# A decoder kernel on eight cores: gathers of expert rows that leave out one to four lanes

**Profile.** The page is one execution under the profiler, slowest core; times in us unless marked ns, Lnnn a source line. Parts: engine busy times, 40 slices in busy tenths (PEclk is TensorE's granted clock), DMA queues, the critical chain, the costliest instruction groups (busy, mean ns, idle before and its releaser), DMA issues.

```text
span 864.9 us, 8138 instructions; the slowest of 8 cores (848.7 to 864.9 us)
## 1 busy us (share of the span) xinstructions
PE 572.7 (66%) x2824; PEld 314.2 (36%) x2824; DVE 503.1 (58%) x1351; ACT 104.3 (12%) x224; POOL 370.6 (43%) x413
## 2 busy tenths in 40 slices
PE   7999999359769778766776766654235488504233
PEld 5988958226335444222222222221002156301000
DVE  2997537187665586447774487544654422557434
ACT  3332211030100010000100001000100122210000
POOL 2100001435646656555666556455564300256650
PEclk9999999669889989998889899899555679955555
DMA  8998337949999999999999999999999899799995
GB/s 289 332 337 288 113 115 253 321 120 313 321 304 288 329 323 334 330 312 316 324 325 318 327 326 323 317 337 328 329 296 331 271 352 318 230 361 298 326 330 193
DMA packets 65640, 257.20 MB, mean 297 GB/s; under 512 B 7312, under 2 KB 7456, under 8 KB 60608
## 3 DMA queue, kind: packets, MB, share of 16 engines
q0 software_dynamic: 55648, 202.02, 71.5%
q1 hardware_dynamic: 9952, 54.66, 18.5%
HBM read 256.52 MB, written 0.13 MB: 297 GB/s over the span
## 4 chain that ended last, share of the span: by engine, by line
DMA 43%; PE 25%; DVE 15%; issue 9%; POOL 5%; ACT 1%; another core or an unknown queue 1%; SPq 1%; POOLq 0%; DVEq 0%
DMA v_rows<-v_dram,expert 23%; DMA u_rows<-u_dram,expert 18%; PE ps L736 7%; PE ps L430 3%; POOL v_rows L385 3%; DVE u_rows L1378 3%; PE ps L443 3%; POOL u_rows L385 2%; PE ps L740 2%; DMA raw<-stream_dram 2%; DVE tmp L1109 2%; PE ps L501 1%; PE ps L685 1%; DVE lo L275 1%
## 5 line engine op out<-in xcount | busy, mean ns | idle before, releaser
L1378 DVE SCALAR_TENSOR_TENSOR u_rows<-u_rows,ps 128x1024 f32<-128x1024 f32 x192 | 232.4, 1220 | 217.7 <-DMA u_rows<-u_dram,expert 166.9
L736 PE MATMUL ps<-v_rows,weight 128*128 128x512 f32 x512 | 271.5, 680 | 122.7 <-DVE weight L1391 56.3
L385 POOL DMA_INDIRECT u_rows<-u_dram,expert x192 | 180.9, 942 | 221.1 <-DVE expert L1348 134.8
L385 POOL DMA_INDIRECT v_rows<-v_dram,expert x192 | 180.6, 941 | 185.3 <-PE ps L736 104.1
L736 PEld LDWEIGHTS ps<-v_rows,weight 128*128 128x128 f32 x512 | 104.7, 216 | 282.3 <-issue 183.7
L740 PE MATMUL ps<-v_rows,weight 128*32 128x256 f32 x512 | 63.3, 601 | 130.1 <-DVE weight L1391 46.8
L740 PEld LDWEIGHTS ps<-v_rows,weight 128*32 128x32 f32 x512 | 14.7, 139 | 177.9 <-DMA v_rows<-v_dram,expert 102.0
L976 ACT ACTIVATE gelu<-dot 128x2 f32<-128x2 f32 x96 | 19.4, 203 | 468.4 <-DVE u_rows L1378 344.1
L430 PE MATMUL ps<-xT_t,raw 128*128 128x160 f32 (+1 forms) x288 | 42.9, 309 | 0.0
L430 PEld LDWEIGHTS ps<-xT_t,raw 128*128 128x128 f32 x288 | 41.1, 190 | 1.2 <-issue 0.2
L1391 DVE TENSOR_SCALAR weight<-ident,gelu,gate 128x128 f32<-128x128 f32 x128 | 39.3, 357 | 0.0
(11 more groups left out here) (293 smaller groups left out, 600.8 us busy)
## 6 DMA issues: line engine op xcount, KB each, us to landing
raw<-stream_dram SPq DMA_DIRECT2D x45, 1024.0 KB, 18.3
u_rows<-u_dram,expert POOLq DMA_INDIRECT x192
v_rows<-v_dram,expert POOLq DMA_INDIRECT x192
ln_par<-ln_dram SPq DMA_DIRECT2D x4, 512.0 KB, 12.8
keys_t<-keys_dram SPq DMA_DIRECT2D x2, 1024.0 KB, 11.7
xT_t<-xT_dram SPq DMA_DIRECT2D x4, 256.0 KB, 7.1
raw<-stream_dram SPq DMA_DIRECT2D x2, 512.0 KB, 6.4
ln_par_b<-ln_b_dram SPq DMA_DIRECT2D x4, 256.0 KB, 15.3
```

Of the source, the lines that this page charges most:

```text
L385: pool.indirect_dma_start(to[:, n % ROWS, :], None, table, bass.IndirectOffsetOnAxis(ap=B.expert[:, u, k:k + 1], axis=0)).then_inc(arrived ...
L736: last = pe.matmul(acc[:, f], B.weight[:, n % ROWS, :], row[:, f], start=first, stop=end, skip_group_check=True)
L1378: dve.scalar_tensor_tensor(r, r, 1.0, h, ALU.mult, ALU.mult, accum_out=B.dot[:, u, k:k + 1]).then_inc(dots, 1)
```

**Timings so far.**

| what | value |
|---|---|
| time, median of 3 runs | 875.93 us |
| the profiled execution: own time, span of its slowest core (3) | 867.05 us, 864.9 us |
| DMA: bytes, mean rate over the span | 257.20 MB, 297 GB/s |
| of them the queue of the gathers | 202.02 MB, 71.5% of 16 engines' span |
| TensorE, VectorE, GpSimd busy | 66%, 58%, 43% |
| median span, cores 0 to 3 and 4 to 7 | 862.7 us, 853.2 us |

**Computes.**

```python
def _peer(h, w_pq, sub_keys, u_tab, v_tab):
...
    top_s, j = lax.top_k(cand, K)
    idx = jnp.take_along_axis(cidx, j, axis=-1)
    gate = jax.nn.softmax(top_s, axis=-1)
...
        a = jnp.einsum('td,thkd->thk', xb.astype(F32), u_tab[ib].astype(F32))
        w = gb * jax.nn.gelu(a, approximate=False)
        return jnp.einsum('thk,thkd->td', w, v_tab[ib].astype(F32))
...
# attention: query qi of a block of W = 128 sees key kj of the two blocks
    diff = W + qi - kj
    in_win = (diff >= 0) & (diff < W)
```

**Modification.** GpSimd's gathers get a bound of 16383 on the index, and a row whose index is above it is left out without an error. From slot 16 of unit 0 to the end of unit 3, a lane below `gone_t[:, 0]` gets 128 added to its high key, so that its index is at least 16384. That is lane 0 on cores 4 to 7 (a token 128 before the core's first own one, out of every own query's window) and lanes 0 to 3 on cores 0 to 3 (padding). Ahead of the gathers of slots 16 to 21, lanes 0 to 3 of the up buffer are set to zero, so the dots of the left-out lanes are zero from there on. Every gather, those of units 4 and 5 too, carries the bound.

```diff
--- before.py
+++ after.py
@@ -87,6 +87,9 @@
 O_BANKS, LATE_BANK = (7, 6), 4
 TURN_BANKS, TURN_LATE = (2, 3), 1
 ROWS = 6
+
+
+GONE_FROM, GONE_LANES = 16, 4
 MASK_UNIT = 4
 
 CHOICE = {2: ("keys", 0), 3: ("keys", 1), 5: ("pairs", 0), 6: ("pairs", 1), 8: ("experts", 0), 10: ("experts", 1)}
@@ -163,7 +166,7 @@
         bias_att = sb("bias_att", [P, WIN])
         bias_part = sb("bias_part", [P, WIN])
         first_t, row_t = sb("first_t", [P, 1]), sb("row_t", [P, 2])
-        lane_t, away_t = sb("lane_t", [P, 1]), sb("away_t", [P, 2, 2])
+        lane_t, away_t, gone_t = sb("lane_t", [P, 1]), sb("away_t", [P, 2, 2]), sb("gone_t", [P, 2])
         cos_t, sin_t = sb("cos_t", [P, 2, HALF]), sb("sin_t", [P, 2, HALF])
         sink_t, norm_t = sb("sink_t", [P, KVH]), sb("norm_t", [P, HEADS])
         stats, mean_var = sb("stats", [P, 2, 2, 6]), sb("mean_var", [P, 2, 2])
@@ -384,8 +387,8 @@
                 n = part(u, k)
                 pool.indirect_dma_start(
                     to[:, n % ROWS, :], None, table,
-                    bass.IndirectOffsetOnAxis(ap=B.expert[:, u, k:k + 1], axis=0)).then_inc(
-                    arrived[n % ROWS], 16)
+                    bass.IndirectOffsetOnAxis(ap=B.expert[:, u, k:k + 1], axis=0),
+                    bounds_check=NKEYS * NKEYS - 1, oob_is_err=False).then_inc(arrived[n % ROWS], 16)
 
             def gather_up(layer, g):
                 u, first = divmod(g * GROUP, SLOTS)
@@ -397,6 +400,9 @@
                     if n >= ROWS:
 
                         pool.wait_ge(dots, n - ROWS + 1)
+                    if GONE_FROM <= n < GONE_FROM + ROWS:
+
+                        own(pool.memset(B.u_rows[0:GONE_LANES, n % ROWS, :], 0.0))
                     rows(tables_u[layer], B.u_rows, u_in, u, k)
 
             def gather_down(layer, g):
@@ -1155,6 +1161,9 @@
                 own(dve.tensor_scalar(away_t[:, c, 0:1], lane_t[:], first_t[:, 0:1], share, ALU.is_lt, ALU.mult))
                 own(dve.tensor_tensor(away_t[:, c, 1:2], away_t[:, c, 0:1], lane_t[:], ALU.mult))
                 own(dve.tensor_scalar(away_t[:, c, 0:1], away_t[:, c, 0:1], -1.0, 1.0, ALU.mult, ALU.add))
+            own(dve.tensor_scalar(gone_t[:, 0:1], first_t[:, 0:1], float(GONE_LANES), 1.0, ALU.min, ALU.max))
+            own(dve.tensor_scalar(gone_t[:, 1:2], lane_t[:], gone_t[:, 0:1], float(NKEYS), ALU.is_lt, ALU.mult))
+            own(dve.tensor_tensor(gone_t[:, 1:2], gone_t[:, 1:2], away_t[:, 0, 1:2], ALU.add))
 
             own(dve.tensor_scalar(bias_att[:], iota[:], row_t[:, 0:1], MASKED, ALU.is_le, ALU.mult))
             for bound, op in ((row_t[:, 1:2], ALU.is_gt), (first_t[:, 0:1], ALU.is_lt)):
@@ -1302,9 +1311,10 @@
                 top16(B.val, B.ix_u, B.sc[:, u % 5], B.cut, range(2 * h0, 2 * h1))
                 if u < A_UNITS:
 
-                    for i in range(2):
+                    first_rows = part(u, h0 * TOPK) < GONE_FROM
+                    for i, to in enumerate((away_t[:, 0, 1:2] if first_rows else gone_t[:, 1:2], away_t[:, 1, 1:2])):
                         last = dve.tensor_scalar(B.ix[:, 2 * h0 + i], B.ix_u[:, 2 * h0 + i], away_t[:, i, 0:1],
-                                                 away_t[:, i, 1:2], ALU.mult, ALU.add)
+                                                 to, ALU.mult, ALU.add)
                     own(last)
                 else:
                     own(dve.tensor_copy(B.ix[:, c], B.ix_u[:, c]))
```

**Effect.** Run time went down by 0.92%.

The changed kernel takes 866.16 us (median of 7, 864.09 to 870.15) against 875.93 us (median of 7, 872.15 to 894.06): a ratio of 0.9908, 95% interval 0.988 to 0.9935. The profiled execution of the changed kernel took 869.2 us and that of the kernel before 867.05, so this pair of traces lies the other way round than the medians. In some executions half of the chip's cores run at a lower granted clock and take longer; ratios and means leave these out, the medians and ranges in us don't.

What follows compares the result with a forecast made beforehand. It took each core's own DMA engines as the bound from about 160 to 650 us. Dropped rows save 11.2 us, memsets cost 1.5, so the slowest core loses about 9; discounted 1 us: 868 us, 8 in 10 between 864 and 879.

Steps and rivals of the forecast that it cites:

- GpSimd has room: Near the start of the gathers, GpSimd issues every 1.2 us against 1.59 us the engines need, hiding part of the memsets.
- what could undo the gain: In the gathers: a lane always on one engine, so nothing gained, 876 us; with dearer gathers and a dry queue, 881 us.
- a way to an unchanged time: In the gathers, only one engine is relieved while others still move eight rows each: 876 us; chance of same 0.33.
- main sum: Slowest core: 11.2 us of dropped rows against 1.5 us of memsets, about 9 us less; median 868 us; faster 0.48.
- 12.5 ns a row: DMA time of one gathered 4 KB row, from 1.59 us for a gather of 128 rows at 329 GB/s.
- the term: Rows dropped in 224 gathers: four in each on cores 0 to 3, saving 11.2 us.
- 1.5 us for six memsets: Six GpSimd memsets near the start of the gathers, each about 1 us plus a wait, partly hidden: 1.5 us counted.
- the 9 us forecast: Whole kernel: the slowest core would lose about 9 us, and the median falls to 868 us with a 1 us discount.
- The single spans: Whole-core times after dropping rows: core 3 from 864.9 to 853.7 us, core 7 from 857.5 to 854.7.

**Why the prediction was right, and where it was not.**

**The main cause.** The kernel became faster, 866.16 us against 875.93, because in 224 of 384 gathers cores 0 to 3, which end last, fetch 124 rows in place of 128, and the gathers run at a limit that all sixteen DMA engines of a core share. The shared limit is shown; what it is, and whether a neighbouring core shares it too, is not. With the bound and the memsets kept but no row left out, the kernel took 0.9995 of the time before, beside 0.9918 for the change on the same chip, and cores 0 to 3 were 9.2 ± 1.3 us longer than with the change (mean spans; ± is a standard error).

**What bounds the kernel.** The prediction said: the DMA engines, full at 329 GB/s, while GpSimd has room. Right for the stretch. Where it asked what could undo the gain, it took them for sixteen engines each at its own pace, and that is wrong. With sixteen lanes left out that make up two whole engines, on core 2 the DMA share fell from 0.98-0.99 to 0.87, the rate stayed at 306 to 309 GB/s against 312 to 316 with nothing left out, and the average row of the other engines came through in 182 ns instead of 204.

**The step that failed.** The prediction weighed a way to an unchanged time, and gave such a time a chance of 0.33. It said that if a lane always goes to the same engine, only that engine is relieved, nothing is gained and the time is 876 us. The premise is true: lanes 0 to 3 stand as four 4-byte packets one behind the other, 6 ns apart, on one engine. The conclusion is false. Leaving out sixteen lanes that belong to two engines brought 0.9793 of the time before, close to the 0.9737 of sixteen lanes spread one on each engine. So the rows left out count on whichever engines they sit. That spreading them brings something more is not excluded: the first rests on four executions, the second on two, and their intervals overlap (0.9723 to 0.9864, 0.9684 to 0.979). The prediction's main sum, which spreads a gather's time evenly over its 128 rows, did not need to know where the lanes sit, and so it held.

**The price of a row.** The prediction took 12.5 ns a row (1.59 us by 128). Against the kernel with nothing left out, or with fewer rows left out, on the same chip, the mean spans gave:

| rows left out on a core | us saved | ns a row |
|---|---|---|
| 896, lanes 0 to 3, cores 0 to 3 | 9.2 ± 1.3 | 10.2 |
| 896, lanes 4 to 7, cores 0 to 3, two chips | 7.0 ± 1.1, 5.5 ± 1.6 | 7.8, 6.1 |
| 672 more, lanes 1 to 3, cores 4 to 7 | 6.1 ± 1.1 | 9.0 |
| 3584, all the lanes of two engines, cores 0 to 3 | 36 ± 4 | 10.1 |
| 3584, one lane on each engine, cores 0 to 3 | 43 ± 3 | 12.1 |

The last is near the 12.5 counted, the others lie below it. For the change the term was too large by about a fifth, 11.2 us in place of 9.2, and the error of 1.3 us doesn't quite exclude that it was right. Why most kernels saved less a row stays open. Engines that weren't full are no reason: between 200 and 650 us, where the rows are left out, their share was 0.94 to 1.00 on core 3 before.

**What it adds.** The prediction counted 1.5 us for six memsets and, in its main sum, nothing for the bound. With both in place and no row left out, cores 0 to 3 were longer by 2.2 ± 0.8 us on one chip and 0.8 ± 1.1 on another, cores 4 to 7 by 1.5 ± 1.5 and 1.9 ± 1.1. The size of the sum was right; the two parts were not tried apart. The bound does cost GpSimd 53 ns a gather (995 against 942), 20 us of busy time in all, and nearly all of it is hidden, as a gather is issued in 1.26 us and needs about 1.6 us of the DMA engines.

**Which core ends last.** The prediction let core 3 fall by 11.2 us and core 7 by 2.8, so that the slowest core gains 9 us. The mechanism held: where cores 0 to 3 were the slow group, their mean went from 872.3 to 864.0 us, that of cores 4 to 7 from 864.8 to 865.2, and the groups now end level. Three measurements of the change, on its first runs and on two further chips, gave 0.9908, 0.993 and 0.9918. That the medians of the first lay 9.8 us apart, so near the 9 us forecast, is in part luck: on the two further chips cores 0 to 3 gained 6.5 ± 1.5 and 8.3 ± 1.2 us, since the rows saved less than was counted for them. The single spans, 853.7 us for core 3 and 854.7 for core 7, were not met by the profiled execution (863.4 and 857.0), and a core's span scatters by as much as the effect from one execution to the next. On a chip where core 5 ends last the gain should be smaller, as it is spared one row only. The change itself was not run there; with as many rows left out, but of lanes 4 to 7, the time was 0.9984 of that before there, and 0.9934 where core 3 was slowest.

**What to carry to other kernels.**

When a trace shows all DMA engines busy, ask whether they are busy or waiting. Empty two of them: if the rate stays and the packets of the others get shorter, they wait on something shared, and what counts is mostly how many bytes are taken off, less from which lanes. Rows that nobody reads are worth leaving out on the cores that end last, and by just enough to bring them level with the rest; here the one lane on cores 4 to 7 hardly paid for its own bound and memsets. Read the value of such a change from the mean spans of core groups over many executions, as two single profiles can lie the other way round.

**What the runs showed of the hardware.**

- A row whose index is over the bound stays in the queue as a 4-byte packet of 9 ns in place of a 4 KB packet of some 200 ns; the count of packets is unchanged (55648).
- The bound makes the gather instruction some 50 ns longer on GpSimd (mean 942 and 995 ns; median 936 to 941 ns before, 988 to 993 with it), whether or not a row is left out.
- A busy DMA engine isn't an engine at its peak: the average 4 KB row took 204 ns with sixteen engines at work and 182 ns with fourteen, at almost the same total rate. The median was 159 ns in both; the share of rows that took over 165 ns fell from 19% to 9.5%.
- Which core ends last belongs to the chip: on one, core 5 in 15 of 19 executions of the kernel before; on another, core 3 in 13 of 19, on a third in 11 of 18.
